# Low parts of the split weights: from GpSimd and VectorE to VectorE alone

### What is the reference?

```python
mod = (c @ ada_w[l] + ada_b[l])[:, None, :]
h = rms_norm(x, norm_mix_g[l]) * (1.0 + scale_mix) + shift_mix
(da_q, da_k, da_v, sw_q, sw_k, sw_v,
 ssm_z, ssm_xbc, ssm_dt, gate_logits) = _split(h @ w_in[l], IN_SPLITS)
...
xbc = lax.conv_general_dilated(xbc, conv_w, ...) + conv_b   # 4 taps per channel
y = ssd_scan(...)
...
merged = g_a * (o_a @ w_a) + g_b * (o_b @ w_b) + g_c * (o_c @ w_c)
x = x + gate_mix * (merged @ w_out[l])
h = rms_norm(x, norm_mlp_g[l]) * (1.0 + scale_mlp) + shift_mlp
x = x + gate_mlp * (jnp.square(jax.nn.relu(h @ w_mlp1[l])) @ w_mlp2[l])
```

### What was edited?

`lo_on_pool` now names units 0 and 1 alone. All others are VectorE's, by calls of `lo_to`, which makes the low parts up to four units past the last one of the named job. Such calls are added in front of each `conv(i)`'s wait for its job, and behind the adaLN pieces of conv3 (`z0`), behind `dt_x(3)` (`z1`), ahead of C's work, and around `dt_x(7)`. Units 2 to 30 so move in the conv part, and 36 units behind it.

```diff
 def lo_on_pool(n):
-    at = n - UNIT["branch_c10"]
-    if 0 <= at <= UNIT["branch_b11"] - UNIT["branch_c10"]:
-        return at == 0 or at % 2 == 1
-    return n < UNIT["gate_c00"] or n % 3 == 0
+    return n < 2
...
                 psum, dst = result(name), area[:, i % 2, :]
+                lo_to(name)
                 dve.wait_ge(*job_done(name))
...
             ada_after("conv3")
+            lo_to("z0")
             conv(4)
...
             dt_x(3)
+            lo_to("z1")
             conv(6)
...
+            lo_to("C")
             dve.wait_ge(*job_done("C"))
...
             ada_after("conv9")
+            lo_to("swq")
             dt_x(7)
+            lo_to("swkv")
```

### What does the profiler show before the change?

The page is one execution under the profiler, slowest core; times in us unless marked ns, Lnnn a source line. Parts: engine busy times, 40 slices in busy tenths (PEclk is TensorE's granted clock), DMA queues, the critical chain, the costliest instruction groups (busy, mean ns, idle before and its releaser), DMA issues.

```text
span 612.2 us, 6636 instructions; the slowest of 8 cores (605.6 to 612.2 us)
## 1 busy us (share of the span) xinstructions
PE 524.1 (86%) x2514; PEld 418.9 (68%) x2514; DVE 429.1 (70%) x425; ACT 285.2 (47%) x369; POOL 225.9 (37%) x88
## 2 busy tenths in 40 slices
PE   0549599989999999779999999996968869788985
PEld 0324467778887988668888888775856758667764
DVE  3598755886688687942653354478487788999995
ACT  5312043253242223424643456456754568777663
POOL 0173434125364221930222103111475326455563
PEclk9977979998998999969999999998998889999999
DMA  8992227171947447423443504548479659789980
GB/s 236 324 307 92 75 97 210 70 267 57 293 134 278 138 161 252 153 88 103 156 142 116 172 1 138 172 147 299 138 231 311 214 191 312 283 274 313 284 301 34
DMA packets 32143, 115.76 MB, mean 189 GB/s; under 512 B 3568, under 2 KB 4080, under 8 KB 31984
## 3 DMA queue, kind: packets, MB, share of 16 engines
q1 hardware_dynamic: 31104, 111.93, 55.1%
q10 hardware_dynamic: 1008, 3.41, 1.6%
HBM read 114.80 MB, written 0.52 MB: 188 GB/s over the span
## 4 chain that ended last, share of the span: by engine, by line
PE 49%; DVE 31%; DMA 6%; ACT 5%; issue 4%; POOL 2%; SPq 1%; DVEq 0%; ACTq 0%
PE acc L450 15%; PE acc L431 15%; DVE w_lo L1298 10%; PE acc L776 7%; DVE ring L1349 5%; DVE ring L1352 4%; DMA ring<-ada_pieces 3%; DMA area<-x_t 2%; ACT w_hi L930 2%; POOL w_lo L377 2%; PE st L809 1%; DVE ring L1802 1%; PE st L759 1%; PE st L459 1%; DMA raw<-w_stream 1%
## 5 line engine op out<-in xcount | busy, mean ns | idle before, releaser
L377 POOL TENSOR_TENSOR w_lo<-raw,w_hi 128x1024 fp32r<-128x1024 f32 x56 | 149.3, 2679 | 299.6 <-ACT w_hi L930 299.6
L930 ACT ACTIVATE w_hi<-raw 128x1024 fp32r<-128x1024 f32 x100 | 103.8, 1057 | 71.5 <-PE acc L450 30.4
L450 PE MATMUL acc<-w_hi,h_hi 128*128 128x512 f32 x256 | 107.7, 421 | 18.7 <-DVE w_lo L1298 6.6
L450 PE MATMUL acc<-w_lo,h_hi 128*128 128x512 f32 x256 | 102.7, 401 | 0.0
L450 PE MATMUL acc<-w_hi,h_lo 128*128 128x512 f32 x256 | 102.5, 400 | 0.0
L1298 DVE TENSOR_TENSOR w_lo<-raw,w_hi 128x1024 fp32r<-128x1024 f32 x44 | 72.3, 1665 | 20.0 <-ACT w_hi L930 19.7
L431 PE MATMUL acc<-h_hi,w_hi 128*128 128x512 f32 (+1 forms) x240 | 76.6, 396 | 3.1 <-POOL w_lo L377 1.2
L431 PE MATMUL acc<-h_lo,w_hi 128*128 128x512 f32 (+1 forms) x240 | 74.9, 388 | 0.0
L450 PEld LDWEIGHTS acc<-w_hi,h_hi 128*128 128x128 f32 x256 | 50.1, 196 | 35.1 <-issue 10.4
L431 PE MATMUL acc<-h_hi,w_lo 128*128 128x512 f32 (+1 forms) x240 | 74.0, 384 | 0.0
L450 PEld LDWEIGHTS acc<-w_hi,h_lo 128*128 128x128 f32 x256 | 49.9, 195 | 11.4
(11 more groups left out here) (289 smaller groups left out, 787.8 us busy)
## 6 DMA issues: line engine op xcount, KB each, us to landing
raw<-w_stream SPq DMA_DIRECT2D x100, 512.0 KB, 5.2
ring<-ada_pieces SPq DMA_DIRECT2D x40, 512.0 KB, 6.2
area<-w_stream SPq DMA_DIRECT2D x30, 512.0 KB, 5.9
maps<-w_stream SPq DMA_DIRECT2D x16, 512.0 KB, 5.6
area<-x_t SPq DMA_DIRECT2D x8, 512.0 KB, 10.4
swb<-w_stream SPq DMA_DIRECT2D x8, 512.0 KB, 6.7
raw<-ada_pieces SPq DMA_DIRECT2D x4, 512.0 KB, 13.9
bias<-da_bias ACTq DMA_DIRECT2D x4, 512.0 KB, 5.5
```

The lines of the kernel that those rows point to most:

```text
L377: pool.tensor_tensor(w_lo[:, n % SPLIT], raw_unit(n), w_hi[:, n % SPLIT].bitcast(F32), ALU.subtract).then_inc(S["lo_pool"], 1)
L450: mm = pe.matmul(result(name)[:, 0:HALF], tile_of(x, k), wt[:, n % SPLIT, w], start=i == 0 and kk == 0 and t == 0, stop=n == units[-1] and ...
L930: act.activation(w_hi[:, n % SPLIT], raw_unit(n), ACT.Copy).then_inc(S["hi_ready"], 1)
```

### What were the times without the change?

| | |
|---|---|
| time, median of 3 runs (lowest to highest) | 613.92 us (613.12 to 615.62) |
| profiled execution, span of its slowest core | 612.2 us |
| cores of that execution | 605.6 to 612.2 us |
| busy: TensorE, VectorE, ScalarE, GpSimd | 524.1, 429.1, 285.2, 225.9 us |
| low parts on GpSimd (L377) | 67, of them 28 from 450 us on |
| low parts on VectorE (L1298) | 79, of them 52 from 450 us on |
| share of the chain that ended last: PE, DVE, DMA, ACT | 49%, 31%, 6%, 5% |

### What was predicted before the run?

The prediction took TensorE to set the pace in the conv part and VectorE from 450 us on. It summed 614 + 23 (waits) - 10 (VectorE relief) = 627 us, range 609 to 643 us.

### Faster or slower?

Run time went up by 1.3%.

The changed kernel took 622.53 us (median of 4 runs; the kernel before 614.22 us, 4 runs), a ratio of 1.0129 with a 95% interval from 1.0102 to 1.0156: slower by 1.3%. One of the four changed runs (652.94 us) ran with a much lower TensorE clock on six of its cores (means of 0.80 to 0.87) and is left out of the ratio, as such runs are in the experiments. The direction and the range of the prediction held here. The terms of its sum did not, and in a later session, in whose profiled execution all cores were granted the full clock at the end, the same kernel was 0.5% faster than the one before. So the direction held with some luck.

What follows compares the result with a forecast made beforehand.

Steps and rivals of the forecast that it cites:

- Unit 8 is ready at about 151 us, TensorE waits some 11 us: At conv4: its low part, queued behind conv(3), dt_x(0) and four ada pieces on VectorE, makes TensorE wait some 11 us.
- The same pattern returns at z1 and swq, 28 us in all, of which 23 stay: Conv part: waits of 11 us at z0, 11 at z1, 6 at swq; later slack hides a little, leaving 23 us.
- From 450 us on VectorE is what TensorE waits for; 10 us less: From 450 us on: 34 us given back on subtractions, about 10 on other work, against 34 us added; net 10 us less.
- +23 and -10: The sum's two terms: 23 us added by conv-part waits, 10 us saved on VectorE from 450 us on.
- The path that it named as strongest to the other side: Waits at z0, z1 and swq mostly hidden (8 us, not 23), tail gains 15 us: 607 us; faster given 0.2.

### Why was the prediction right in direction and range, and wrong in its terms?

**The main cause.** The change made TensorE wait in the conv part for low parts that stand too late in VectorE's queue: 11.4 us ahead of conv4, 3.4 us ahead of conv6, 5.8 us ahead of swkv, 1.9 us ahead of k0 and 2.7 us in z0 in the changed kernel's trace. The conv part so ended 13.4 us later. With that half of the change alone (units 2 to 30 moved) the kernel took 630.0 us for 615.3, and with three subtractions of the changed kernel moved ahead of `dt_x` and the adaLN pieces it took 594.0 us. The same kernel without that move took 612.6 us with the same full clock at the end (the kernel before took 615.3 and 615.4 us beside them). The conv part of the one ended at 285.7 us, of the other at 303.5. The work is the same; only the place differs.

**"Unit 8 is ready at about 151 us, TensorE waits some 11 us": right.** The low part was there at 152.9 us and the wait was 11.4 us, as TensorE too came 1.6 us later than in the trace before. The row of `conv(3)`'s end, the wait of `dt_x` for ScalarE and the 0.75 us steps were enough to see it.

**"The same pattern returns at z1 and swq, 28 us in all, of which 23 stay": the term that was mis-sized.** The three waits came to 20.6 us, all waits for VectorE's low parts to 25.2, and the conv part was 13.4 us longer; with that half of the change alone the kernel took 15 us more. At swq the wait, ahead of swkv, was 5.8 us, as forecast (6). At z1 it was 3.4 us and not 11: VectorE took up `conv(5)` as soon as TensorE had ended that block (it waited 2.4 us for it), while at z0 it was late with `conv(3)` already. So at z0 TensorE was ready for conv4 already 5.9 us after VectorE had begun `conv(3)`, and at z1 it was ready for conv6 only 11.2 us after VectorE had begun `conv(5)`. The rest of the difference is that VectorE, which stood 3.7 us for ScalarE ahead of `dt_x(0)`, had no such wait behind `conv(5)`. The prediction copied one gap to a place with another phase. It also left out a credit: the kernel before lost 8.3 us in one wait, behind adaLN steps that GpSimd's work stretched from 0.75 to 2.7 us, and this wait went. And it left out a debit: TensorE ran at half its clock behind each of the waits ahead of conv4, conv6, swkv and k0, and its busy time in the conv part rose by 2.7 us.

**"From 450 us on VectorE is what TensorE waits for; 10 us less": right in kind, too small.** With only the units from 31 on moved the kernel took 595.9 us, 19 us less than the kernel before. VectorE's busy time from the first gating product on fell from 138.6 to 123.6 us, by 15 and not 10. The subtractions came out as forecast (52 took 99.5 us, 80 now took 97.6; the forecast had left out five of the 52), and its other work gave back 13 us and not 10. About 8 us were won ahead of the up blocks and 11 us from there on. A VectorE subtraction that met GpSimd's work took up to 3.46 us, one alone 1.22 us; GpSimd's own took 2.7 us. The 28 subtractions on GpSimd so lengthened VectorE's own instructions by 49 us (36 on its subtractions, 13 on the rest), 1.7 us each on average: more than the 1.22 us that VectorE needs to make one.

The Trainium skill says why, on the page "SBUF — State Buffer", section "Who interferes with whom": VectorE and GpSimd share a port pair that one instruction holds exclusively, and a VectorE instruction with at most one SBUF input outside the two-port modes doesn't contend. The trace agrees: the conv taps with one input in PSUM took 1.28 us each, beside GpSimd's subtractions and without them, while SBUF-only adaLN steps went from 0.75 to as much as 2.8 us.

**What the prediction did not see: the gain at the end depends on TensorE's clock.** Over five up blocks the kernel before keeps VectorE busy all the time, 34.3 us at a granted clock of 1.00. Behind the change TensorE is busy all the time: 29.6 us at 1.00, and 34.1 us at 0.81. At 0.81 TensorE was busy all the time in the kernel before too, so there the change can't win. In the execution profiled first, six of eight cores were granted 0.81 there, between the levels of 1.2 and 2.4 GHz, and won nothing (100.3 us from the first up block on, for 99.8), and the slowest core sets the time: the change cost 1.3%. In a later session all cores kept 1.00 and the same kernel took 612.6 us, 0.5% less than the kernel before. To make TensorE slower by work instead of by clock, one matmul per unit was added at the end: the changed kernel rose by 14.9 us, the kernel before by 2.3. So +15 in the conv part, -8 behind it, and between 0 and -11 at the end give the +8 and the -3 us that were measured. A forecast of 627 us from +23 and -10 was near 622.5 us because the first term was too large and the second was cut by a clock that it had not considered. That is luck: two errors of opposite sign, and even the direction hangs on the clock. The path that it named as strongest to the other side gave 607 us, which lies outside its own range of 609 to 643 us; with the full clock 612.6 us was measured.

What grants 0.81 instead of 1.00 stays open. The Trainium skill, on the page "TensorE: Matmul & The Clock Gate", section "Seeing it yourself", tells of a current limiter that takes a whole die to 13/16 of the clock, 0.81, when several of its cores run dense matmuls. The level agrees with the trace. "The whole die" does not: in the profiled execution before, cores 0 and 1 stood at 0.81 from 520 us on and cores 2 and 3 of the same die at 1.00, and in the later session all eight cores ran the same dense end at 1.00. Here the measurement decides. Whether the change itself, which keeps TensorE busier there, makes 0.81 more likely is open too: it was granted to four cores in the one profiled execution before and to six in the changed kernel's.

### What carries over to other kernels?

When work moves to a queue that has spare time on average, look for each piece at what stands ahead of it and when its reader is ready: three subtractions out of 73, moved ahead of `dt_x` and the adaLN pieces, were worth 18.6 us (612.6 to 594.0). Price the phase at each place anew. And when an engine that sets the pace is relieved, ask which one comes next and how much its clock may vary: here the next one was TensorE, and at 0.81 of its clock nothing was left of 11 us. A change of about 1% can turn its sign with that clock, so compare kernels in more than one session.

### What did the runs show of the hardware that was not expected?

- Behind each of the four waits ahead of conv4, conv6, swkv and k0 TensorE ran at half its clock for a while. After 11.4 idle us ahead of conv4 the granted clock is 0.51 (the 1.2 GHz level) from 153 to 159 us and 1.00 (2.4 GHz) from 159 us on; behind the other three it is near 0.5 too:

```profile
153.00:159.00 6.00, 5.87 (x14) 4.64 (x15) 4.61 (x4) 1.06 (x1) 0.00 (x0) 0.51 0.60 186
159.00:167.00 8.00, 8.00 (x39) 6.62 (x37) 0.00 (x0) 0.00 (x0) 0.00 (x0) 1.00 0.53 188
...
197.00:199.00 2.00, 2.00 (x6) 1.53 (x5) 2.00 (x2) 0.00 (x0) 0.00 (x0) 0.50 0.89 262
272.20:274.50 2.30, 2.30 (x11) 2.30 (x12) 2.30 (x3) 0.00 (x0) 0.00 (x0) 0.50 0.62 208
292.50:295.00 2.50, 2.50 (x7) 1.92 (x7) 2.35 (x3) 0.99 (x3) 0.00 (x0) 0.50 0.34 102
```

  conv4's 48 matmul records took 13.85 us, conv5's 10.94 us: 2.9 us on top of a wait of 11.4 us. The kernel before started conv4 at half the clock too, behind a shorter wait, and took 12.1 us for it, from 140.12 us to the end of this row:

```profile
151.60 0.62 PE L431 MATMUL acc<-h_hi,w_lo 128*128 128x512 f32 x2
```

  So the change added 1.8 us of slower work there.
- The same program had a granted clock of 0.81 in its dense last 100 us on some cores and 1.00 on others, in one execution, and 1.00 on all eight in a later session: 100.3 us against 87.6 us for the same stretch.
- GpSimd's subtractions stretched not only VectorE's own subtractions but other SBUF-only steps beside them (0.75 to as much as 2.8 us), while taps with an input in PSUM kept their 1.28 us. In the conv part VectorE so was busy as long with 32 low parts of its own (149.7 us from 80 us to the second mask sum, on the slowest core) as with 2 (150.3 us).
